# A causal mask added by TensorE instead of VectorE, and a new order of the softmax loop around it

### What is the reference?

```python
s = jnp.einsum('bcqgnd,bcsgd->bcqgns', qb, kb) * (HEAD_DIM ** -0.5)
p = masked_softmax(s, mask[None, :, None, None, :])      # mask: key not after the query
o = jnp.einsum('bcqgns,bcsgd->bcqgnd', p.astype(vb.dtype), vb)
```

### Which lines change?

The mask and an identity matrix are stored as bfloat16, two to a 32-bit column of the constants. In each round TensorE adds identity x mask to the last 128 columns of both score banks, as a second matmul of the same accumulation, and VectorE's add is gone. ScalarE makes the exponentials of round n before it copies the transposed probabilities of round n-3, instead of after. VectorE inverts the row sums of round n in the same round, behind its copy, instead of those of round n-1 in front of it.

```diff
+def _halved(a):
+    return (np.asarray(a, np.float32).view(np.uint32) >> 16).astype(np.uint16).view(np.float32)
...
-    put("causal", np.where(i[None] > i[:, None], NEG, 0.0))
+    put("ident16", _halved(np.eye(P)))
+    put("causal16", _halved(np.where(i[None] > i[:, None], NEG, 0.0)))
...
+        ident16, causal16 = const("ident16").bitcast(BF16), const("causal16").bitcast(BF16)
...
                         for v in range(NKV):
                             k = slice(v * HD, (v + 1) * HD)
-                            ins = pe.matmul(bank[2 * (n % 2) + v][:, 0:w], QT[k, g, t * P:w], KT[k, b, 0:w], start=True, stop=True)
+                            pe.matmul(bank[2 * (n % 2) + v][:, 0:w], QT[k, g, t * P:w], KT[k, b, 0:w], start=True, stop=False)
+                        for v in range(NKV):
+                            ins = pe.matmul(bank[2 * (n % 2) + v][:, t * P:w], ident16, causal16,
+                                            start=False, stop=True)
                         ins.then_inc(sem("scored"), 1)
...
                     for n in range(NA + LAG + 2):
-
-                        if LAG <= n < NA + LAG:
-                            keep_probsT(nc.scalar, n - LAG, 0)
                         if n < NA:
                             w = (AU[n][0] + 1) * P
                             act.wait_ge(sem("maxed"), n + 1)
...
                                                accum_out=rsum[:, 2 * n + v:2 * n + v + 1]).then_inc(sem("probs_made"), 1)
+                        if LAG <= n < NA + LAG:
+                            keep_probsT(nc.scalar, n - LAG, 0)
...
-                            own = both[:, :, w - P:w]
-                            step(dve, dve.tensor_tensor(own, own, const("causal").unsqueeze(1).to_broadcast([P, NKV, P]), ALU.add),
-                                 "dve_done")
                             dve.tensor_reduce(nmax[:, 2 * n:2 * n + 2], both, AX, ALU.max, negate=True).then_inc(sem("maxed"), 1)
-
-                        if 1 <= n <= NA:
-                            dve.wait_ge(sem("probs_made"), 2 * n)
-                            dve.reciprocal(rinv[:, 2 * n - 2:2 * n], rsum[:, 2 * n - 2:2 * n]).then_inc(sem("rsum_inverted"), 1)
                         if n >= LAG:
                             keep_probsT(nc.vector, n - LAG, 1)
+                        if n < NA:
+                            dve.wait_ge(sem("probs_made"), 2 * n + 2)
+                            dve.reciprocal(rinv[:, 2 * n:2 * n + 2], rsum[:, 2 * n:2 * n + 2]).then_inc(sem("rsum_inverted"), 1)
```

More of the change, by code:

```diff
@@ L23 @@
 F32R = mybir.dt.float32r
+BF16 = mybir.dt.bfloat16
 I32 = mybir.dt.int32
```

### What does the profiler show before the change?

One profiled execution on the slowest core, in us unless ns is written; L12 is line 12 of the kernel. 1 busy time (PEld: TensorE's weight loads), 2 busy tenths in 40 slices (PEclk: granted clock), 3 DMA queues, 4 the chain that ended last, 5 costly groups with the idle time before them and its releaser, 6 DMA issues. The chain is left out here.

```text
span 2032.8 us, 38718 instructions
## 1 busy us (share of the span) xinstructions
PE 1887.5 (93%) x15661; PEld 1778.0 (87%) x15661; DVE 1154.6 (57%) x1963; ACT 832.9 (41%) x1809; POOL 693.5 (34%) x470
## 2 busy tenths in 40 slices
PE   6999788988699999999999997989987999999998
PEld 6999556988499999999989984678866999999998
DVE  4589666543445545454528887755535454545454
ACT  4594366443533131313146833654444331313130
POOL 2325435230033333333323443543201333333331
PEclk8999989998999999999999998999989999999999
DMA  4220520423532222222222214232344222222221
GB/s 157 85 76 30 165 61 25 116 85 89 141 89 78 85 82 84 83 84 83 84 86 70 78 45 130 63 79 59 93 151 104 84 84 84 84 84 84 84 84 47
DMA packets 200638, 175.79 MB, mean 86 GB/s; under 512 B 11356, under 2 KB 198030, under 8 KB 200334
## 3 DMA queue, kind: packets, MB, share of 16 engines
q1 hardware_dynamic: 200354, 173.30, 28.0%
q10 hardware_dynamic: 108, 0.03, 0.0%
HBM read 162.67 MB, written 10.62 MB: 85 GB/s over the span
## 5 line engine op out<-in xcount | busy, mean ns | idle before, releaser
L418 POOL TENSOR_TENSOR WX<-RAW,WX 128x2048 fp32r<-128x2048 f32 (+2 forms) x48 | 222.7, 4639 | 525.1 <-ACT WX L414 525.1
L2385 DVE TENSOR_TENSOR sq<-sq 128x288 f32<-128x288 f32 x128 | 157.1, 1232 | 196.6 <-ACT sq L2354 196.6
L418 POOL TENSOR_TENSOR m_wl<-RAW,m_wh 128x2048 fp32r<-128x2048 f32 x36 | 166.5, 4625 | 284.9 <-ACT m_wh L414 284.9
L430 PE MATMUL bank<-UH,m_wl 128*128 128x288 f32 x640 | 188.6, 295 | 0.0
L429 PE MATMUL bank<-UL,m_wh 128*128 128x288 f32 x640 | 188.5, 295 | 0.0
L428 PE MATMUL bank<-UH,m_wh 128*128 128x288 f32 x640 | 188.4, 294 | 0.0
L430 PE MATMUL bank<-UH,WX 128*128 128x288 f32 x576 | 169.8, 295 | 0.0
L429 PE MATMUL bank<-UL,WX 128*128 128x288 f32 x576 | 169.6, 294 | 0.0
L428 PE MATMUL bank<-UH,WX 128*128 128x288 f32 x576 | 169.5, 294 | 0.0
L2404 DVE TENSOR_TENSOR OT<-bank,rstd 128x288 f32<-128x288 f32 x128 | 58.2, 455 | 183.1 <-PE bank L430 183.1
L2407 DVE TENSOR_TENSOR XT<-XT,OT 128x288 f32<-128x288 f32 x128 | 156.3, 1221 | 4.4
(11 more groups left out here) (385 smaller groups left out, 5820.9 us busy)
## 6 DMA issues: line engine op xcount, KB each, us to landing
RAW<-in_w_up SPq DMA_DIRECT2D x32, 1024.0 KB, 5.4
RAW<-in_w_down SPq DMA_DIRECT2D x32, 1024.0 KB, 5.1
RAW<-in_w_in SPq DMA_DIRECT2D x20, 1024.0 KB, 5.2
R<-in_cache_nsa_kv SPq DMA_DIRECT2D x128, 64.0 KB
HT<-in_cache_nsa_kv SPq DMA_DIRECT2D x128, 64.0 KB, 2.6
RAW<-in_w_in SPq DMA_DIRECT2D x6, 1056.0 KB, 5.2
R<-in_cache_nsa_kv SPq DMA_DIRECT2D x48, 128.0 KB, 3.0
out<-R SPq DMA_DIRECT2D x10, 512.0 KB, 4.6
```

Source lines behind the costliest of these rows:

```text
L418: eng.tensor_tensor(S.granule(S.wl, i, w)[:, chunks], S.granule(S.raw, i, w)[:, chunks], S.granule(S.wh, i, w)[:, chunks].bitcast(F32), AL ...
L430: ins = pe.matmul(out, wl[:, c, cols], ah[:, c, n], start=False, stop=(c == KC - 1))
L2385: dve.tensor_tensor(relu[n % 4], relu[n % 4], relu[n % 4], ALU.mult).then_inc(sem("relu_squared"), 1)
```

### What were the times without the change?

| | |
|---|---|
| time, median of 3 runs | 2034.58 us (2034.46 to 2039.91) |
| profiled execution, its own time | 2034.58 us |
| its span in the trace | 2032.8 us |
| mean granted TensorE clock, of full speed | 0.969 |
| busy: TensorE, its weight loads | 1887.5 us (93%), 1778.0 us (87%) |
| busy: VectorE, ScalarE, GpSimd | 1154.6 us (57%), 832.9 us (41%), 693.5 us (34%) |
| score matmuls, both layers (line 1337) | 256 instructions, first at 265.8 us, last at 1335.4 us |
| masking adds, both layers (line 1439) | 64 instructions, median 433 ns |

### What did the forecast say?

The prediction took TensorE to bound the attention loop. Mask matmuls 8.5 us plus new order 4.5 us minus removed adds 2.5 us made 10.5 us slower: 2045 us, likely between 2036 and 2055 us, 0.65 chance of slower.

### What happened to the run time?

New time over old: 1.0102, so slower.

The changed kernel takes 2057.3 us (2055.7 to 2062.35) against 2037.24 us: ratio 1.0102, 95% interval 1.0078 to 1.0127. It is 20 us slower, about twice the loss that was forecast and just outside the forecast range of 2036 to 2055 us. Its profiled execution took 2054.93 us, with a span of 2053.1 us.

What follows compares the result with a forecast made beforehand.

Steps and rivals of the forecast that it cites:

- the mask's price on TensorE: Two added matmuls of 128 columns in every round of the attention loop: 0.13 us a pair, 8.5 us over 64 rounds.
- the gain from the removed adds: 64 masking adds gone from VectorE save time only while the loop fills: 1 to 1.5 us in each of two layers.
- the new order: Reordered ScalarE and VectorE work in the attention loop adds a ring: 0.07 us on each of 64 rounds, 4.5 us.
- TensorE ends last in the loop before, and the masking adds lie beside it: Mid-loop, TensorE is busy all 20.00 us, 1.81 us a round with 256 keys; VectorE's 0.43 us add runs beside it.
- the ring: Reduction through exponentials and ScalarE's copy to TensorE's next phases, 256 keys: 4.1 us for two rounds, 2.05 against 1.94 a round.
- VectorE's wait for the exponentials: In rounds with 128 keys, VectorE also waits for the exponentials before it can go on; no separate size given.
- Sum: Whole kernel: 8.5 us for mask matmuls plus 4.5 us for the order minus 2.5 us for removed adds, 10.5 us slower.

### Why was the forecast right in its direction and half as large as the loss?

**The main cause.** ScalarE now copies the transposed probabilities out of PSUM behind the exponentials instead of in front of them, and TensorE's next transposes must wait for that copy to empty their one bank. That makes a ring of two rounds: scores and mask, row maximum, exponentials, copy, transposes, values, scores. With ScalarE's order alone put back the rounds fell from 3.37, 2.75, 2.13 and about 1.5 us (512, 384, 256 and 128 keys) to 3.18, 2.53, 1.88 and 1.23 us, and the loops of both layers from 168.9 us to 153.3 us, 15.6 us of the 20.7 us lost. 10.5 us of these lie in the rounds from the sixth score of a layer to its last, which ran at the full granted clock in both kernels (63.3 against 58.07 us a layer). The other 5.1 us lie where the loop fills and empties, and there the changed kernel was also granted a lower clock (1.00 is 2.4 GHz): 0.77 in both fillings against 1.00 and 0.88, and 0.68 in the first layer's emptying, which took 6.75 us where the second layer's took 5.25 us at 1.00. How the rest of the 5.1 us divides between the wait and the clock is not shown. With the order as changed but two banks in turn for these transposes, the rounds between tile changes were 3.18, 2.53 and 1.88 us (512, 384 and 256 keys) as well, so the path is the bank and not ScalarE's load.

**The rest** is VectorE's new order: it waits for the exponentials of a round before it may reduce the next scores. With ScalarE's order put back and VectorE's left as changed, the two loops took 153.3 us against 148.3 us with both put back; 4.3 of the 5.0 us lie where the loop fills, with waits of 1.52 us in a round. In the first layer the clock was 1.00 with either order of VectorE, and the filling took 13.34 against 11.47 us; in the second it was 0.88 against 1.00, so a part of the 5.0 us is the clock's. In the rounds behind the filling VectorE's order cost nothing: 58.07 us a layer with either. Put back alone, with ScalarE's copy still late, it gave back 6.3 us of the loops (168.9 to 162.6 us). That the mask moved to TensorE costs nothing on balance: with both orders put back the kernel took 2041.07 us, ratio 0.9997 to the kernel before (0.9982 to 1.0013).

The direction came out right partly by luck. 6.0 of the 10.5 us that were forecast were the mask's price on TensorE less the gain from the removed adds, and together these came to nothing; only the new order, priced at 4.5 us, made the kernel slower.

Point by point:

- *TensorE ends last in the loop before, and the masking adds lie beside it.* Right for 512, 384 and 256 keys. With no mask at all and the old orders these rounds stayed at 3.11, 2.46 and 1.81 us.
- *The adds' removal saves 1 to 1.5 us a layer while the loop fills, 2.5 us in all.* Too small. Without any mask the loops were 1.7 and 2.6 us shorter, 4.3 us in all, with part of it in the rounds of 128 keys (1.16 us against up to 1.41 us). 0.9 us of it goes with the granted clock, which stayed at 1.00 in one of the two fillings (10.97 us) and was 0.86 in the other (11.88 us), against 0.87 before the change; with like clocks some 3.4 us are left.
- *The mask matmuls cost 0.13 us a round, 8.5 us in all.* Too large: 0.07 us a round, 1.88 against 1.81 us and 3.18 against 3.11 us, some 4.5 us over 64 rounds. They end 0.29 us after they begin, but the next loads start after 0.07 us. The price had been scaled from float32 transposes, whose 0.59 us for four held 0.17 us in which the weight loads stood idle before the next phase.
- *The new order costs 4.5 us.* This step failed: it cost 20.6 us (168.9 - 148.3). The path was named, but its size was wrong in two places. In the rounds, the ring was put at 4.1 us for two rounds with 256 keys; it takes 326.62 - 322.35 = 4.27 us in the trace after. The mask's start to the reduction's takes 0.32 us where 0.13 us was priced, the copy's end to the transposes' loads takes 0.12 us, and the copy ends 0.27 us behind the exponentials, not 0.39 us. Against a TensorE round of 1.88 us the ring is 0.25 us a round longer. The forecast compared it with 1.94 us, the matmuls being priced too high, and then spread 0.07 us over the rounds, less than its own 0.11 us. Measured it was 0.19 us with 512 keys, 0.22 with 384, 0.25 with 256 and nearly 0.3 with 128: 10.5 us from the sixth score of each layer to its last. The other 10.1 us lie where the loop fills and empties, and there the forecast put the new order at nothing. VectorE's wait for the exponentials was expected with 128 keys, where it cost nothing (1.23 us a round with either order), and not in the filling, where it alone cost 4.3 us, part of that with the lower clock.
- *Sum.* The terms of mask and filling (+8.5 and -2.5 us, measured +4.5 and -4.3 us) came out 6 us lower together, and the order's 16 us higher, so the loss was 20 us and not 10.5 us.

On the busy share: between 305 and 325 us the changed kernel shows TensorE busy for 19.56 of 20.00 us, though its rounds are 9% longer with 384 keys (2.75 against 2.53 us) and 13% longer with 256 keys (2.13 against 1.88 us) than with ScalarE's order put back. The Trainium skill, Perfetto Trace Analysis, section "Identifying the Most-Contended Engine", says that the busy share of matmuls does not tell how near a kernel is to its limit; this trace agrees, by those numbers.

### What carries over to other kernels?

Before an operation is moved later in an engine's order, ask which buffer it empties and who waits for that buffer; price the ring that closes there, with its hand-overs, against the round of the engine that ends last, for every size of round and for the rounds in which the loop fills and empties: half of the 20.6 us lay there. An idle stretch ahead of an engine's main work can be the place where a small copy is free: here the copy cost nothing while ScalarE waited for the row maximum, and 0.2 to 0.3 us a round behind the exponentials. When a change has several parts, measure them one by one: the part that gave the change its name was neutral here, and two reorderings beside it lost 20 us.

### What was not expected of the hardware?

Two bfloat16 matmuls of 128 columns took 0.07 us of TensorE's round between the scores and the transposes, though their records end 0.28 to 0.29 us after the start. The weight loads stand idle for 0.17 us at the change from transposes to values and again from values to scores, but the transposes' loads follow the mask's without such a gap. The Trainium skill, TensorEngine Tiling (Array Packing), section "Key Properties", says that a change of tiling mode drains TensorE; these two gaps agree, since mask and transposes both use the full array (128*128) and the values (128*64) and scores (64*128) do not. At the third change, from scores to mask, the loads stand idle between 0.12 us with 128 keys and 0.76 us with 512, so that gap goes with the length of the scores and says nothing for or against it. That the missing change of mode is what made the mask cheap was not tried by itself.
